# Rotation of each projected tile one tile later in the first block of a four-layer transformer kernel

### Which function is being tuned?

```python
def _dsa(q, k, v, qi, ki, wi):            # kind "a": 4 heads, one key head
    ...
        rel = jax.nn.relu(jnp.einsum('bqhd,bsd->bqhs', qin, ki).astype(jnp.float32))
        score = jnp.einsum('bqh,bqhs->bqs', win.astype(jnp.float32), rel) * idx_scale
        ...
        _, sel = lax.top_k(score, n_sel)   # 128 keys of each query
    ...
def _mixing(h, w_in, qn_a, kn_a, qn_c, kn_c, sinks, g_out, w_o, cos, sin):
    p = h @ w_in
    qa, ka, va, qi, ki, wi, qb, kb, vb, qc, kc, vc = jnp.split(p, _split_points(), axis=-1)
    qa = _rope(_rms(qa.reshape(B, L, N_HEADS_A, HEAD_DIM), qn_a), cos, sin)
    ka = _rope(_rms(ka.reshape(B, L, 1, HEAD_DIM), kn_a), cos, sin)[:, :, 0]
    qi = _rope(qi.reshape(B, L, N_IDX_HEADS, IDX_DIM), cos, sin)
    ki = _rope(ki.reshape(B, L, 1, IDX_DIM), cos, sin)[:, :, 0]
    oa = _dsa(qa, ka, va, qi, ki, wi)
    ob = _stick_breaking(...)              # kind "b": qb, kb, vb, without rotation
    qc = _rope(_rms(qc.reshape(B, L, N_HEADS_C, HEAD_DIM), qn_c), cos, sin)
    kc = _rope(_rms(kc.reshape(B, L, N_KV_C, HEAD_DIM), kn_c), cos, sin)
    oc = _swa_sinks(qc, kc, vc, sinks)     # kind "c": window of 128, 8 heads, 2 key heads
    o = jnp.concatenate([oa, ob, oc], axis=2)
    o = _rms(o, g_out).reshape(B, L, MIX_WIDTH)
    return o @ w_o
```

### What was edited?

In the first block's list the rotation of a tile comes three tiles behind its projection in place of two; the sum of squares stays one tile behind. One more chunk of side work stands at the end of the dense list. The first windowed attention group starts at 0.33 of the woven stretch in place of 0.24.

```diff
@@ -338,8 +338,8 @@
         out = []
         if 0 <= m - 1 < 16 and TILES1[m - 1] in NORMED:
             out.append(("pss", TILES1[m - 1]))
-        if 0 <= m - 2 < 16 and TILES1[m - 2] in ROPED:
-            out.append(("rope", TILES1[m - 2]))
+        if 0 <= m - 3 < 16 and TILES1[m - 3] in ROPED:
+            out.append(("rope", TILES1[m - 3]))
         return out
 
     def tile(m):
@@ -359,8 +359,8 @@
     for m in range(8, 16):
         steps = tile(m)
         dense += [[st] for st in steps[:-1]] + [[steps[-1]] + side(m)]
-    dense += [side(16), side(17)]
-    o += woven((0.0, 0.92, dense), (0.24, 1.0, group_slots(range(NC1))),
+    dense += [side(16), side(17), side(18)]
+    o += woven((0.0, 0.92, dense), (0.33, 1.0, group_slots(range(NC1))),
                (0.0, 1.0, rounds + [[("seldone", i)] for i in range(1, QT)]))
```

### What does the profiler show before the change?

How to read it: one execution, slowest core, us unless ns; L and a number is a source line. 1 busy time by engine, 2 the same in 40 slices (tenths; PEclk the granted TensorE clock), 3 DMA queues, 4 the chain that set the end, 5 groups by cost and what they waited for, 6 DMA issues and landing times.

```text
span 3539.7 us, 33580 instructions
## 1 busy us (share of the span) xinstructions
PE 3192.5 (90%) x12312; PEld 2192.8 (62%) x12312; DVE 1755.1 (50%) x3758; ACT 705.4 (20%) x1539; POOL 832.0 (24%) x704
## 2 busy tenths in 40 slices
PE   6877989999987788999979998899997998899996
PEld 3334548888733454888864452488884444378886
DVE  1375337775327543777542265495833347152343
ACT  2233320000113332000012241220202133121110
POOL 0120113444312011344430000144340000124442
PEclk8987799999998788999999978899998978899998
DMA  4111313443211001344221100144420210112221
GB/s 194 57 39 72 143 60 113 173 179 110 90 48 48 24 1 60 130 156 183 106 76 67 71 1 0 72 172 161 179 103 28 76 48 1 48 48 95 77 91 48
DMA packets 38546, 304.89 MB, mean 86 GB/s; under 512 B 4192, under 2 KB 4320, under 8 KB 23920
## 3 DMA queue, kind: packets, MB, share of 16 engines
q1 hardware_dynamic: 38352, 302.68, 23.3%
q0 software_dynamic: 32, 0.07, 0.0%
HBM read 300.63 MB, written 2.10 MB: 86 GB/s over the span
## 4 chain that ended last, share of the span: by engine, by line
PE 78%; DVE 11%; issue 4%; ACT 3%; DMA 2%; POOL 1%; DVEq 0%; SPq 0%; POOLq 0%; ACTq 0%
PE bank L950 43%; PE bank L928 16%; PE bank L1039 4%; PE bank L1294 1%; DVE SPT L2265 1%; PE bank L1147 1%; PE bank L1089 1%; PE bank L1278 1%; PE bank L1076 1%; PE bank L1026 1%; DMA ring<-in_slabs 1%; DVE sel L1931 1%; PE bank L1285 1%; PE bank L1013 1%; DVE m L1930 1%
## 5 line engine op out<-in xcount | busy, mean ns | idle before, releaser
L855 POOL TENSOR_TENSOR SPT<-ring 128x512 f32<-128x512 f32 (+2 forms) x140 | 170.3, 1216 | 1863.3 <-DMA ring<-in_slabs 1244.6
L928 PE MATMUL bank<-hT,ring 128*128 128x512 f32 (+1 forms) x960 | 422.2, 599 | 14.6 <-ACT hT L1604 6.5
L950 PE MATMUL bank<-U,ring 128*128 128x256 f32 x1728 | 406.5, 380 | 0.0
L950 PEld LDWEIGHTS bank<-U,ring 128*128 128x128 f32 x1728 | 326.3, 190 | 43.3
L928 PEld LDWEIGHTS bank<-hT,ring 128*128 128x128 f32 (+1 forms) x960 | 181.3, 190 | 252.1 <-issue 246.1
L1750 DVE SCALAR_TENSOR_TENSOR nw<-sel,c,nw 128x256 f32<-128x256 f32 x504 | 321.8, 638 | 23.2 <-DMA sel<-in_mod_pieces 5.5
L950 PE MATMUL bank<-hT,ring 128*128 128x256 f32 x1216 | 299.8, 397 | 22.4 <-ACT hT L1604 8.6
L950 PE MATMUL bank<-U,SPT 128*128 128x256 f32 x1296 | 311.2, 379 | 0.1
L950 PE MATMUL bank<-hT,SPT 128*128 128x256 f32 x1216 | 287.3, 379 | 0.0
L950 PEld LDWEIGHTS bank<-hT,ring 128*128 128x128 f32 x1216 | 230.3, 195 | 70.9 <-issue 17.2
L950 PEld LDWEIGHTS bank<-U,SPT 128*128 128x128 f32 x1296 | 246.2, 190 | 33.9 <-POOL SPT L860 0.5
(11 more groups left out here) (293 smaller groups left out, 4164.6 us busy)
## 6 DMA issues: line engine op xcount, KB each, us to landing
ring<-in_slabs SPq DMA_DIRECT2D x88, 2048.0 KB, 8.0
sel<-in_mod_pieces SPq DMA_DIRECT2D x144, 512.0 KB, 3.8
ring<-in_slabs SPq DMA_DIRECT2D x8, 1536.0 KB, 7.1
ring<-in_slabs SPq DMA_DIRECT2D x8, 1280.0 KB, 6.0
ring<-in_slabs SPq DMA_DIRECT2D x4, 1664.0 KB, 7.0
ring<-in_slabs SPq DMA_DIRECT2D x2, 1808.0 KB, 7.3
cst<-in_consts SPq DMA_DIRECT2D x1, 2120.0 KB, 24.3
ring<-in_slabs SPq DMA_DIRECT2D x2, 1056.0 KB, 5.3
```

The source lines that it names most:

```text
L855: pool.tensor_tensor(e1, a21, a22, ALU.add).then_inc(*pool_order.up())
L928: mm = pe.matmul(dst, lhs(k), rhs(k), start=(k == 0), stop=(k == n - 1))
L950: mm = pe.matmul(into[j][:, c:c + HALF], lhs[:, k, :], rhs[:, k, :], start=(begin and k == 0), stop=(end and k == kp - 1))
```

### How long did it take before?

| what | value |
|---|---|
| median of 3 runs | 3539.12 us (3535.72 to 3542.89) |
| profiled execution, its own time | 3541.45 us |
| its span in the profile | 3539.7 us |
| TensorE matmul busy | 3192.5 us (90% of the span) |
| VectorE busy | 1755.1 us (50%) |
| GpSimd busy | 832.0 us (24%) |
| ScalarE busy | 705.4 us (20%) |
| mean granted TensorE clock | 0.913 |

### Faster or slower?

Run time stayed within half a per cent, up by 0.37%.

| | before | after |
|---|---|---|
| median | 3539.12 us (5 runs, 3535.44 to 3544.79) | 3552.67 us (5 runs, 3549.73 to 3556.52) |
| ratio to before | | 1.0037, 95% interval 1.0023 to 1.0052 |
| profiled execution, its own time | 3541.45 us | 3550.62 us |
| span in the profile | 3539.7 us | 3548.8 us |

What follows compares the result with a forecast made beforehand. TensorE was taken as nearest to a bound, with gaps set by short chains over ScalarE, GpSimd and VectorE. Terms of +2, +5, -3 and +1 gave 5 us per layer, +10 for two, +7 after overlap: 3546 us, range 3531 to 3560.

Steps and rivals of the forecast that it cites:

- The rotation did not wait for the normalised tile: First-block rotations: each waits 1.47 us for ScalarE's read freeing the small bank, so putting them off leaves those waits.
- The index scores: Index scores after the sixth tile's side work: they start only once the later rotation ends; +2 us per layer.
- The fifth group's scores: Fifth attention group, directly behind the last rotation it needs with no projection step between: +5 us per layer.
- A rival: Woven stretch: the groups' chain sets the pace, so later fifth-group scores only move the wait; within 2 us of the change.
- The shorter wait of a pair: Sum of squares and rotation at 220.64: wait falls from 4.48 to 1.47 us with groups a tile later; -3 per layer.
- Fewer projection steps between the groups' steps: Woven stretch, where products already wait up to 4.72 us for the out bank: +0 to 3, say +1 per layer.
- an overlap: Whole kernel: some overlap taken off the two-layer sum of +10 us, leaving +7.
- the likeliest case of 3546: Whole kernel: the forecast time of 3546 us, from +7 us.
- the credit: Both layers: the shorter pair wait (-3 per layer) and late groups (+1 per layer) together, -4 us.
- the deduction: Whole kernel: the -3 us taken off the two-layer sum for overlap.
- the slower side: Whole kernel: slower by over 0.2%, chance 0.42.
- The strongest way to the other side: Group chains with VectorE less loaded: 4.48 and 4.72 us waits vanish per layer, 18 us less about 10; 3531 us.

### Why the prediction held, and where its terms were off

**Main cause.** The change is slower because it makes TensorE wait twice in each first-block layer for a rotation that has only just been issued. With the late rotation ahead of the index scores alone, the kernel took 6.7 us more (3546.99 us, ratio 1.0019); moving the fifth attention group's scores two projection steps away from the rotation that they need took 6.0 us off the change (ratio 1.0020 in place of 1.0037). These two make 12.7 of the 13.1 us; the first has an interval from 3.5 to 9.9 us, the second is a difference of two ratios whose intervals (1.0010 to 1.0030 and 1.0023 to 1.0052) still touch. With both repaired and all the rest of the change kept, the kernel took 3533.66 us, a ratio of 0.9984 (0.9972 to 0.9996): nothing of the loss is left. What such a wait costs has two parts: TensorE's idle time, and matmuls that run at a lower granted clock behind it.

**The rotation did not wait for the normalised tile.** The forecast said that the time between sum of squares and rotation bought nothing, since each rotation waits for ScalarE's read of the one small bank that both use. It does: the wait is 1.47 us in front of the rotation before and after the change, with a tile of distance more. An operand that is ready earlier is worth nothing here, where the bank is what ends the wait last.

**The index scores: right mechanism, too small.** The forecast gave 2 us in each layer; the experiment gave 3.4 (half of 6.7). In the traces the time from the rotation that stands ahead of the index scores to the last of these scores went from 15.69 us (136.71 to 152.40) to 19.54 (134.57 to 154.11), 3.9 more. The forecast let the scores start 6.68 us after that rotation, when VectorE is through; they started after 6.83 us, and the waits between the scores and ahead of them grew by 2.0 us in all, which is the 2 us that it had given. What it left out is that the first scores also ran slower after the gap: the first three sets of four matmuls took 1.22, 1.23 and 1.65 us in place of 0.70, 0.70 and 0.92, 1.8 us more, since the granted clock had fallen in the wait. Windows before, scores just after side work:

```profile
137.70:139.80 2.10, 1.31 (x9) 0.63 (x8) 1.28 (x1) 0.66 (x2) 2.02 (x2) 1.00 0.00 0
```

and after the change, the 5.70 us without a matmul, and the first two sets of scores:

```profile
135.70:141.40 5.70, 0.00 (x1) 0.03 (x1) 4.21 (x4) 0.00 (x0) 3.45 (x3) 0.79 0.00 0
141.40:144.70 3.30, 2.44 (x8) 1.04 (x8) 0.84 (x2) 0.69 (x3) 0.00 (x0) 0.50 0.00 0
```

The clock is 1.00 (2.4 GHz) in the first and 0.50 (1.2 GHz) in the last, after the engine had stood idle. The Trainium skill, in "TensorE: Matmul & The Clock Gate", section "What's actually happening", says that a gate passes full or half clock by how busy the engine has been of late; the trace agrees, with 0.50 behind the idle stretch.

**The fifth group's scores: the wait is there as estimated, but it is not what its removal gave back.** The forecast was 5 us in each layer, from the first group's wait of 4.39 us; that one has a projection step of 1.9 us between rotation and scores, and the fifth group has none. The wait is 5.70 us in both layers, and with the scores two projection steps later, which left 1.40 us of it, the kernel gained 3.0 us in each layer. A rival, that the chain of the groups sets the pace and only moves the wait, foresaw no gain from this. For the idle time it is right: in that run the waits for the bank that takes the products with the values rose from 19.2 to 23.3 us in the first layer, and TensorE's idle time in the woven stretch stayed at 43.9 us against 44.1. The stretch became 4.0 us shorter all the same, as its 442 matmuls took 135.66 us in place of 139.48, at a granted clock of 0.86 against 0.84. In the second layer it is 4.0 us too, with 1.6 of idle and 2.4 of busy time. The eight matmuls of the fifth group's scores themselves took 1.22 us behind the wait of 5.70 us and 0.72 us behind the one of 1.40. These are single traces of each kernel; which of the gaps sets the clock of the rest of the stretch was not tested apart.

**The shorter wait of a pair: right at its place, not seen in the end.** The forecast took 3 us off in each layer: 4.48 us behind the groups' exponentials should become 1.47. It did, to the hundredth, in both layers, and all nine waits of the first layer together went from 17.0 to 13.9 us, which is -3.1. But with the groups late, the rotations as before and the steps alternating as in the change, the kernel took 3541.41 us, a ratio of 1.0006 (0.9992 to 1.0019), so +2.1 us with an interval from -2.8 to +6.7. The shorter wait is in that run too (1.47 us), though the next pair's wait grew there from 2.41 to 3.83 us. Together with the cost of late groups (+1 in each layer) it was forecast at -4 us, outside the interval. With the rotations late as well and both waits repaired the rest of the change measured -5.7 us, or about -2.7 without the bank waits that this run sheds (an estimate, from 1.47 us in each layer), and -4 would fit there. So this term is small or nothing, and the runs do not fix it closer.

**Fewer projection steps between the groups' steps: forecast at +1 us in each layer, more at the bank itself.** In the change the waits for the products' bank grew by 7.1 us in the first layer, while 6.5 us of waits of the output's turning went; one took the place of the other, and nothing was left over to gain.

**The ledger.** Forecast for two layers: +4 for the index scores, +10 for the fifth group, -4 for the shorter pair and the late groups together, and -3 for an overlap that no row stood behind; +7. Measured: +6.7, +6.0, and 0.4 left of 13.1 for all the rest. So the measured time lies inside the range of 3531 to 3560, and the likeliest case of 3546 was 6 us too low: the fifth group's term was too large by 4, which the index scores' (too small by 3), the credit (4, not seen in this sum) and the deduction (3) outweighed. Two things temper this. The errors go both ways and partly cancel, and the slower side had been given a chance of 0.42 only. And the parts do not close exactly: the change without its late rotations ahead of the index scores took 6.7 us less (ratio 1.0018), with the fifth group's scores moved 6.0 us less, and with both 18.8 us less. The 6 us between 12.7 and 18.8 lie within the intervals of the four ratios (some 8 us together, an estimate), so it may be chance.

**The strongest way to the other side.** It had waits of 4.48 and 4.72 us vanish in each layer. The first went down to 1.47 us and no further. At the end of the stretch products still wait 2.78 and 3.21 us, so it did not come about.

### What carries over to other kernels?

Before a producer is put off, look for every consumer that stands by position in the list, and count what lies between the two afterwards: here both costs came from consumers that stayed, or landed, directly behind a step that used to be a tile old. Then ask which resource ends the producer's own wait; if it is a bank shared with its neighbour, distance buys nothing. Price a new wait by idle time and by the pace of the matmuls behind it, and look at where the idle time goes when the wait is removed: here one repair left the idle time as it was and still made the kernel faster. Where streams of steps are woven by fractions, a change of one count moves all the neighbourhoods, so compare the order of steps and not only the fractions.

### What did the runs show that was not expected?

A chunk without any step at the end of the stream of projection steps was worth 17 us: 3558.19 us (ratio 1.0053) without and 3541.41 (1.0006) with it, both with groups late and rotations as before. In the first layer's stretch the sums of TensorE's waits hardly differ (44.8 us idle against 43.1), but the same 441 matmuls took 141.73 us against 135.42. The second layer's stretch shows the same once more, 143.57 us against 135.10 for 441 matmuls, with 44.8 and 41.0 us idle. Windows of the 30 us behind the first group's scores, without the chunk:

```profile
215.00:245.00 30.00, 23.70 (x76) 12.55 (x76) 17.25 (x62) 14.21 (x49) 3.90 (x3) 0.77 0.19 70
```

and with it:

```profile
214.00:244.00 30.00, 21.91 (x76) 11.58 (x76) 17.15 (x61) 14.09 (x49) 3.90 (x3) 0.83 0.19 70
```

The same 76 matmuls, 1.8 us longer at a granted clock of 0.77 in place of 0.83. So gaps of nearly the same sum can cost differently by where they fall, with more of the matmuls behind them at the lower clock. That the slower matmuls are where most of the difference lies is read from the traces of one execution each, and the one with the chunk was the fastest of its twelve (3533.20 us); which neighbourhood of steps lets the clock fall was not tested and stays open.

The kernel with both waits repaired measured 5.7 us faster than before, and it sheds 3 us of bank waits. Its trace fits those 3 us and no more: its second layer's first feed-forward matmul (L953 there, L950 before) starts 2.7 us earlier (1403.82 against 1406.55 us).

```profile
1403.82 1.15 PE L953 MATMUL bank<-hT,ring 128*128 128x256 f32 x2 [3.10 <-ACT hT L1404]
```

The other 6.8 of the 9.5 us between the two spans lie behind that place, where nothing was changed (2126.4 us in place of 2133.2). The trace of the change, slower by 13 us in the medians, has the same 2126.4 us there. So an untouched part moves by 7 us from trace to trace, and a difference between two whole spans of that size says nothing about an edit. Why that part takes one time or the other stays open.
